# The opening reordered: norm_mix, the unit matrix and x's tiles loaded first, weight splits set among the operand's rows, the first block begun half by half

**Profile.** How to read it: one execution, slowest core, us unless ns; L and a number is a source line. 1 busy time by engine, 2 the same in 40 slices (tenths; PEclk the granted TensorE clock), 3 DMA queues, 4 the chain that set the end, 5 groups by cost and what they waited for, 6 DMA issues and landing times.

```text
span 2452.1 us, 42690 instructions
## 1 busy us (share of the span) xinstructions
PE 2372.6 (97%) x18594; PEld 2117.8 (86%) x18594; DVE 1380.0 (56%) x1988; ACT 1071.3 (44%) x1651; POOL 166.5 (7%) x204
## 2 busy tenths in 40 slices
PE   6999999999999999999999999999999999999895
PEld 6999999988887688988987987987987998989774
DVE  4468675665566445445544444444445565666666
ACT  5444444444444344344443443443444444544442
POOL 0010112211221000000000000000000000000001
PEclk9999999999999999999999999999999999999998
DMA  6545444434444475445655555555555556566543
GB/s 228 179 144 176 137 151 152 156 112 123 131 140 139 149 267 184 138 139 187 198 183 187 189 182 180 188 189 178 183 188 167 184 173 189 172 186 184 172 155 120
DMA packets 233335, 415.75 MB, mean 170 GB/s; under 512 B 28409, under 2 KB 49404, under 8 KB 231868
## 3 DMA queue, kind: packets, MB, share of 16 engines
q1 hardware_dynamic: 213708, 385.39, 49.2%
q10 hardware_dynamic: 19440, 27.64, 3.2%
HBM read 402.41 MB, written 18.44 MB: 172 GB/s over the span
## 4 chain that ended last, share of the span: by engine, by line
PE 90%; DVE 5%; ACT 3%; issue 1%; DMA 0%; SPq 0%; POOL 0%; ACTq 0%; DVEq 0%; POOLq 0%
PE bank L712 46%; PE bank L715 30%; ACT weights_head L672 2%; DVE weights_rest L679 2%; PE bank L1555 1%; PE bank L1565 1%; PE bank L1562 1%; PE bank L2005 1%; PE bank L1997 1%; PE bank L1882 1%; PE bank L1990 1%; PE bank L1264 1%; PE bank L1898 1%; PE bank L1258 1%; PE bank L1538 0%
## 5 line engine op out<-in xcount | busy, mean ns | idle before, releaser
L679 DVE TENSOR_TENSOR weights_rest<-weights_raw,weights_head 128x1024 fp32r<-128x1024 f32 (+1 forms) x696 | 851.6, 1225 | 844.2 <-ACT weights_head L672 834.8
L672 ACT ACTIVATE weights_head<-weights_raw 128x1024 fp32r<-128x1024 f32 (+1 forms) x696 | 735.0, 1057 | 1051.0 <-PE bank L712 558.2
L712 PE MATMUL bank<-operand_head,weights_head 128*128 128x256 f32 x1968 | 583.8, 297 | 5.1 <-DVE weights_rest L679 2.7
L712 PE MATMUL bank<-operand_rest,weights_head 128*128 128x256 f32 x1968 | 556.1, 283 | 0.0
L712 PE MATMUL bank<-operand_head,weights_rest 128*128 128x256 f32 x1968 | 555.7, 282 | 0.0
L712 PEld LDWEIGHTS bank<-operand_head,weights_head 128*128 128x128 f32 x1968 | 375.8, 191 | 27.6 <-issue 12.1
L712 PEld LDWEIGHTS bank<-operand_rest,weights_head 128*128 128x128 f32 x1968 | 376.4, 191 | 0.4
L712 PEld LDWEIGHTS bank<-operand_head,weights_rest 128*128 128x128 f32 x1968 | 376.0, 191 | 0.0
L712 PE MATMUL bank<-second_operand_head,weights_head 128*128 128x256 f32 x1280 | 360.9, 282 | 2.1 <-DVE h L764 1.3
L712 PE MATMUL bank<-second_operand_rest,weights_head 128*128 128x256 f32 x1280 | 358.0, 280 | 0.0
L712 PE MATMUL bank<-second_operand_head,weights_rest 128*128 128x256 f32 x1280 | 356.4, 278 | 0.0
(11 more groups left out here) (388 smaller groups left out, 2359.2 us busy)
## 6 DMA issues: line engine op xcount, KB each, us to landing
weights_raw<-in_w_in_dram SPq DMA_DIRECT2D x120, 1024.0 KB, 5.2
weights_raw<-in_mlp_w_up_dram SPq DMA_DIRECT2D x64, 1024.0 KB, 5.2
weights_raw<-in_mlp_w_down_dram SPq DMA_DIRECT2D x64, 1024.0 KB, 5.1
weights_raw<-in_w_out_dram SPq DMA_DIRECT2D x32, 1024.0 KB, 5.1
weights_raw<-in_xattn_wk_dram SPq DMA_DIRECT2D x16, 1024.0 KB, 6.3
weights_raw<-in_xattn_wv_dram SPq DMA_DIRECT2D x16, 1024.0 KB, 5.4
weights_raw<-in_xattn_wq_dram SPq DMA_DIRECT2D x16, 1024.0 KB, 5.1
weights_raw<-in_xattn_wo_dram SPq DMA_DIRECT2D x16, 1024.0 KB, 5.2
```

The costliest lines, as they stand in the source:

```text
L672: self.act.activation(head, raw, ACT.Copy).then_inc(self.head_made, 1)
L679: self.dve.tensor_tensor(rest, raw, head.bitcast(F32), ALU.subtract).then_inc(self.rest_made, 1)
L712: m = pe.matmul(bank[:, o:o + T], w[:, k, c * P:(c + 1) * P], x[:, kt, :], **kw)
```

**Starting point.**

| what | value |
|---|---|
| median of 3 runs | 2458.07 us |
| the profiled execution, its own time | 2453.44 us |
| its span | 2452.1 us |
| TensorE busy, whole span | 2372.6 us (97%) |
| VectorE, ScalarE, GpSimd busy | 1380.0, 1071.3, 166.5 us |
| TensorE busy, 0 to 31 us | 11.97 us of 31.00 |
| TensorE busy, 31 to 75 us | 43.94 us of 44.00 |
| TensorE busy, 75 to 300 us | 224.34 us of 225.00 |
| TensorE busy, 2270 to 2331 us | 54.39 us of 61.00 |
| TensorE busy, 2392 to 2452 us | 32.98 us of 60.00 |

**Task.**

```python
def first_block(x, mem, norm_mix, w_in, ...):
    ...
        xn = _rmsnorm(h, norm_mix[l])
        y = xn @ w_in[l]
        o_gdn = _gdn_group(y[..., :GDN_COLS], gdn_conv_w[l], gdn_A_log[l], gdn_dt_bias[l], gdn_norm_w[l])
        o_rwkv = _rwkv_group(y[..., GDN_COLS:], rwkv_mu[l], ...)
        mixed = jnp.concatenate([o_gdn, o_rwkv], axis=-1).astype(h.dtype)
        h = h + mixed @ w_out[l]
        h = h + _cross_attention(_rmsnorm(h, norm_xattn[l]), _rmsnorm(mem, norm_mem[l]), ...)
        hn = _rmsnorm(h, norm_mlp[l])
        h = h + jnp.square(jax.nn.relu(hn @ mlp_w_up[l])) @ mlp_w_down[l]
    return _rmsnorm(h, norm_final)

def second_block(x, w_in, w_out, t5_bias, na_rpb, ln_gain, ln_bias):
    ...  # one product, dilated attention and neighbourhood attention, one product, layer norm
```

**Change tried.** On SyncE the rows of norm_mix (into a tile of their own), the unit matrix (the first 128 columns of the constants) and x's two tiles are loaded first, then the first two weight loads, then the remaining constants, the parameter rows and the other weights. TensorE turns norm_mix alone, then six pairs, and begins the first block at once: each half waits for its own pair's rest; pairs 6 and 7 are turned ahead of halves 1 and 2, and the parameters' and the table's products stand ahead of half 3. On ScalarE and VectorE the four first weight splits lie between the pairs; copying the parameters and making the tables come after the rests. The order strings shift by a few places at the beginning of the mixers, and near the end of the attentions, where the last steps of a and c come a few pieces earlier. The rest of the strings is the same and is cut here.

```diff
@@ -182,33 +182,33 @@
...
-            "26bg17bg13b3r75br6br3br2br2br5brbrbr2br3br7brbr2brbr2brbrb2rbr2br2brbr3brbr3br5b2r24b2rb2r14br21br3b"
...
+            "28bg9bg14b3r83br6br3br2br2br5brbrbr2br3br7brbr2brbr2brbrb2rbr2br2brbr3brbr3br5b2r24b2rb2r14br21br3br"
...
-            "sk6sksk2g3srsgsr2sksk7sksk7sksks3rsrs4r2s3r2srkryskyrys2ysyrsyrys3rsr2sksk2ysr2ysysysysyr2sksky2rsrs"
...
+            "3sk2sk3s2k2gsrsgsr4sksk7sksk7sksks3rsrs4r2s3r2srkryskyrys2ysyrsyrys3rsr2sksk2ysr2ysysysysyr2sksky2rs"
...
-            "4sk4sgrsr2srgsrgsrg19srsrs6rs5rs5rs4rsrsyr2ys2ysyrsyrsyrsrs2rs2rsrysyrysyrysyry2sy2rs2rs2rsry3r2syry"
...
+            "8skg2rsrgsrgrg22srsrs6rs5rs5rs4rsrsyr2ys2ysyrsyrsyrsrs2rs2rsrysyrysyrysyry2sy2rs2rs2rsry3r2syrysysys"
...
@@ -220,16 +220,16 @@
...
-            "a3ba2b2a31bcbc2bc9b2a2ba46bca8bcbc2b2c5ba3ba2b2a15bc2bc2bc5b2aba48b"
+            "a3ba2b2a31bcbc2bc9b2a2ba46bca8bcbc2b2c5ba3ba2b2a13bcbcbc3ba2baba52b"
...
-            "cs2csas2asa3s2k2sc2scs2csaskask2a15skskcscs2csas2asa3s5kcsc2scscasa2s2ask20s"
+            "cs2csas2asa3s2k2sc2scs2csaskask2a15skskcscs2csas2asa3s5kcscs2casasasask22s"
...
-            "csas2asa3s2ks2kcscsc2s2cs2ascas2a2sa6s2k9s2cs2csas2asa3s2ks2kc3k2cscascsasas2ksaca2sa3s2k6s2k6s3k2s3"
-            "ksks3ks9k"
+            "csas2asa3s2ks2kcscsc2s2cs2ascas2a2sa6s2k9s2cs2csas2asa3s2ks2kc3k2cscacasasacsas2ksa5s2k6s2k6s3k2s3ks"
+            "ks3ks9k"
...
@@ -527,8 +527,9 @@
             nc.alloc_semaphore("weights_" + x) for x in ("head_made", "rest_made", "used", "bank0_made"))
         self.bank_read = [nc.alloc_semaphore(f"product_bank{g}_read") for g in range(2)]
 
-        self.x_in, self.c_in, self.rows_in, self.tables_in = (
-            arrivals(x + "_arrived") for x in ("x", "constants", "rows", "tables"))
+        self.x_in = [arrivals(f"x{t}_arrived") for t in range(NT)]
+        self.first_in, self.c_in, self.rows_in, self.tables_in = (
+            arrivals(x + "_arrived") for x in ("first", "constants", "rows", "tables"))
         self.tables_out, self.copied = arrivals("tables_stored"), arrivals("tables_copied")
         self.y_sem = [arrivals(f"silu_stored{c}") for c in range(4)]
         self.mem_in = arrivals("mem_arrived")
@@ -541,8 +542,8 @@
         self.stored = arrivals("out_stored")
 
         self.zeroed = marks("memory_set", "rows", "half")
-        self.turned = marks("parameters_turned", "rows")
-        self.par_in = marks("parameters_kept", "par")
+        self.turned = marks("parameters_turned", "mix", "rows")
+        self.par_in = marks("parameters_kept", "mix", "par")
 
         self.n_act = marks("norm_scalar", "sq0", "sq1", *(f"h{i}" for i in range(8)))
         self.n_pool = marks("norm_gpsimd", "mean", "rstd")
@@ -774,6 +775,8 @@
         for t in range(NT):
             if t:
                 self.act.wait_ge(*self.n_act.at("sq0", u))
+            if u == 0:
+                self.act.wait_ge(self.x_in[t].sem, 16)
             self.act.activation(self.junk[:, :], x[:, t, :], ACT.Square, accum_out=self.ss[:, t:t + 1]) \
                 .then_inc(*self.n_act.inc(f"sq{t}", u))
 
@@ -791,42 +794,36 @@
             i = self.dve.tensor_scalar(self.diag[:, t, :], self.c("ident"), self.rstd[:, t:t + 1], None, ALU.mult)
         i.then_inc(*self.n_dve.inc("scale", u))
 
-    def tensor_turn(self, u, x):
-
-        self.pe.wait_ge(*self.n_dve.at("scale", u))
-        for pair in range(KT // 2):
-            bank = self.ps[2 + pair % 6]
-            if pair == 5:
-
-                self.pe.wait_ge(*self.tab_dve.at("t5"))
-            if pair >= 6:
-                self.pe.wait_ge(*self.n_dve.at(f"r{pair - 6}", u))
-            for c in range(2):
-                for t in range(NT):
-                    ct = 2 * pair + c
-                    m = self.pe.matmul(bank[:, c * T + t * P:c * T + (t + 1) * P], x[:, t, ct * P:(ct + 1) * P],
-                                       self.diag[:, t, :], start=True, stop=True)
-            m.then_inc(*self.n_pe.inc(f"t{pair}", u))
-
-    def scalar_heads(self, u, gain):
-        for pair in range(KT // 2):
-            self.act.wait_ge(*self.n_pe.at(f"t{pair}", u))
-            for c in range(2):
+    def tensor_turn(self, pair):
+
+        V, bank = self.n_dve, self.ps[2 + pair % 6]
+        if pair == 0:
+            self.pe.wait_ge(*V.at("scale"))
+        if pair >= 6:
+            self.pe.wait_ge(*V.at(f"r{pair - 6}"))
+        for c in range(2):
+            for t in range(NT):
                 ct = 2 * pair + c
-                i = self.act.activation(self.operand[0][:, ct, :], self.ps[2 + pair % 6][:, c * T:(c + 1) * T], ACT.Copy,
-                                        scale=self.pcol(gain, ct))
-            i.then_inc(*self.n_act.inc(f"h{pair}", u))
-
-    def vector_rests(self, u, gain):
-        for pair in range(KT // 2):
-            self.dve.wait_ge(*self.n_act.at(f"h{pair}", u))
-            for c in range(2):
-                ct = 2 * pair + c
-                src = self.ps[2 + pair % 6][:, c * T:(c + 1) * T]
-                out, h = self.operand[1][:, ct, :], self.operand[0][:, ct, :].bitcast(F32)
-                i = self.dve.scalar_tensor_tensor(out=out, in0=src, scalar=self.pcol(gain, ct), in1=h, op0=ALU.mult,
-                                                  op1=ALU.subtract)
-            i.then_inc(*self.n_dve.inc(f"r{pair}", u))
+                m = self.pe.matmul(bank[:, c * T + t * P:c * T + (t + 1) * P], self.x_nat[:, t, ct * P:(ct + 1) * P],
+                                   self.diag[:, t, :], start=True, stop=True)
+        m.then_inc(*self.n_pe.inc(f"t{pair}"))
+
+    def scalar_heads(self, pair):
+        self.act.wait_ge(*self.n_pe.at(f"t{pair}"))
+        for c in range(2):
+            ct = 2 * pair + c
+            i = self.act.activation(self.operand[0][:, ct, :], self.ps[2 + pair % 6][:, c * T:(c + 1) * T], ACT.Copy,
+                                    scale=self.mix_gain[:, ct:ct + 1])
+        i.then_inc(*self.n_act.inc(f"h{pair}"))
+
+    def vector_rests(self, pair):
+        self.dve.wait_ge(*self.n_act.at(f"h{pair}"))
+        for c in range(2):
+            ct = 2 * pair + c
+            i = self.dve.scalar_tensor_tensor(out=self.operand[1][:, ct, :], in0=self.ps[2 + pair % 6][:, c * T:(c + 1) * T],
+                                              scalar=self.mix_gain[:, ct:ct + 1], in1=self.operand[0][:, ct, :].bitcast(F32),
+                                              op0=ALU.mult, op1=ALU.subtract)
+        i.then_inc(*self.n_dve.inc(f"r{pair}"))
 
 
 
@@ -2207,8 +2204,13 @@
 
     def sync_program(self):
         sp, t = self.sp, self.t
-        sp.dma_start(self.x_nat[:, :, :], self.x_tok).then_inc(*self.x_in.inc())
-        sp.dma_start(self.cst[:, :], t["consts"]).then_inc(*self.c_in.inc())
+        at, n = PAR["norm_mix"]
+        sp.dma_start(self.mix_rows[:, :], t["norm_mix"][0].rearrange("(n c) -> n c", c=P)).then_inc(*self.first_in.inc())
+        sp.dma_start(self.cst[:, 0:P], t["consts"][:, 0:P]).then_inc(*self.first_in.inc())
+        for i in range(NT):
+            sp.dma_start(self.x_nat[:, i, :], self.x_tok[:, i, :]).then_inc(*self.x_in[i].inc())
+        run(self.sync_stream(0, 2))
+        sp.dma_start(self.cst[:, P:], t["consts"][:, P:]).then_inc(*self.c_in.inc())
         sp.wait_ge(*self.zeroed.at("rows"))
         rows = self.rows
         for name, (at, n) in PAR.items():
@@ -2230,7 +2232,7 @@
         sp.dma_start(self.a_dt[:, 0, :], t["gdn_A_log"][0].partition_broadcast(P)).then_inc(*self.rows_in.inc())
         sp.dma_start(self.a_dt[:, 1, :], t["gdn_dt_bias"][0].partition_broadcast(P)).then_inc(*self.rows_in.inc())
         around = BLOCKS[B_IN2].half // 2
-        run(self.sync_stream(0, around))
+        run(self.sync_stream(2, around))
         walk(ORDER["attention"]["sync"], w=self.sync_stream(around, HALVES // 2), a=self.first_pairs(self.sync_pair),
              c=self.second_pairs(self.sync_pair))
         for i in range(NT):
@@ -2242,13 +2244,13 @@
 
     def tensor_program(self):
         pe = self.pe
-        pe.wait_ge(self.rows_in.sem, 16 * (len(PAR) + 3))
-        pe.wait_ge(self.c_in.sem, 16)
-        for a in range(2):
-            m = pe.transpose(self.ps[2][:, a * P:(a + 1) * P], self.rows[:, a, :], self.c("ident"))
-        m.then_inc(*self.turned.inc("rows"))
-        self.tensor_tables()
-        self.tensor_turn(0, self.x_nat)
+        pe.wait_ge(self.first_in.sem, 32)
+        pe.transpose(self.ps[3][:, 0:KT], self.mix_rows[:, :], self.c("ident")[0:KT, 0:KT]).then_inc(*self.turned.inc("mix"))
+        for pair in range(6):
+            if pair == 1:
+
+                pe.wait_ge(*self.par_in.at("mix"))
+            self.tensor_turn(pair)
         walk(ORDER["mixers"]["tensor"], b=self.tensor_stream(), g=self.tensor_heads(), r=self.tensor_pairs())
         follow = lambda u, c: {2: lambda: self.tensor_follow(u, c)} if c >= 0 else {}
         for c in range(4):
@@ -2273,14 +2275,25 @@
```

(77 more changed lines are left out.)

**Effect.** Run time stayed within half a per cent, up by 0.36%.

The kernel became slower: 2466.72 us (median of 6 runs, 2464.42 to 2466.91) against 2457.65 us for the kernel before (6 runs, 2455.46 to 2460.05), a ratio of 1.0036 with a 95% interval of 1.0023 to 1.0049. The forecast was 2452.4 us, between 2448.5 and 2456.

A forecast was written before the change was run, and what follows sets the result against it. A chain of arrivals and small steps holds TensorE back in the opening; from the first product on TensorE is the bound. Sum: 2458.1 - 5.5 + 0.3 - 0.5, about 2452.4 us, 8 times in 10 between 2448.5 and 2456.

The forecast's parts named there:

- The start of the turn and of the first block: Opening: power ready at 13.8 us, turn at 14.3, 4.5 us earlier; six pairs take 7.5; first half begins at about 21.8.
- The end of the first block: Opening, first block: ends near 42.3 us instead of 47.8, 5.5 us gained, with two turned pairs (1.7 us) inside it.
- The parameter rows arriving too late: First block: weights loaded ahead push these rows far beyond 30 us, TensorE waits; with attention waits about 2464 us; slower: 0.04.
- Less 0.3 for new waits: Opening: 0.3 us taken off the 5.5 us gained by the end of the first block, for new waits.
- Later work hides none of this, since TensorE stays nearly full: After the first block: the opening's gain of 5.5 us, less 0.3, lasts, as TensorE stays nearly full.
- The attention's order, 0.5 us of gain: End of the kernel: TensorE waits 8.4 us for attention rows; the last pairs' steps move a few pieces earlier, gaining 0.5 us.

**Why the prediction was wrong.**

It forecast 2452.4 us, faster by 0.2%, and the kernel came out 0.36% slower (2466.72 us against 2457.65 us). The main cause of the measured outcome is not in the opening: the change's new tile of 64 bytes in each partition moved the second operand by 64 bytes, and TensorE's products that read it run slower there. (The second operand is the turned and split input that the cross attention's queries and the MLP multiply with their weights; it has tiles of its own, taken behind the new one.) A run of 768 of them takes 92.39 us instead of 90.70 us. An unused tile of 64 bytes just ahead of the second operand, in the kernel before and with no other edit, made it slower by 13 us (2467.86 us against 2454.91 us). The same tile just behind the second operand did nothing (2455.51 us). And the change with its new tile taken behind all others, so that the second operand stays in place, took 2453.96 us against 2456.36 us for the kernel before. That is inside the forecast's range, 2448.5 to 2456, but a gain of 2.4 us and not of 5.7.

Point by point:

- **The start of the turn and of the first block: right.** The sum had the second square wait for the second tile of x, the power that gives the row norms ready at 13.8 us, the turn at 14.3 and the first half of the first block at 21.8. The trace has the power ready at 12.83 (12.12 + 0.71), the turn at 13.48 and the first half at 21.73. The square of x's second tile began at 9.66 instead of the 10.5 that was allowed, and the six pairs took 8.25 us instead of 7.5: 25 of their 48 products started 0.21 us apart before the pace rose to 0.11, and in the kernel before only 12 did. The two misses nearly cancel.
- **The end of the first block: right.** Forecast near 42.3, measured 42.45, where the kernel before was at 47.8. The two turned pairs took 0.89 us each, as summed (1.7 us for both).
- **The parameter rows arriving too late (the strongest way to the other side): did not happen.** Their products began at 29.96, straight behind the third half. That way named a time near the measured one, 2464 us, by luck: the late rows were not there, and the new waits on the attention's scores came to 1.4 us in that trace (2.9 us against 1.5), not several.
- **"Less 0.3 for new waits": mis-sized.** One wait alone, at the start of the second block, is 2.08 us: TensorE needs ScalarE's copy of the first block's result 5 us sooner than before, and the copy ended only at 44.38. ScalarE's squares of mem (4 us) and three weight heads stand in front of it, and the changed order string sets the third head there, which itself has to wait for the end of the first block. Smaller waits follow: 0.3 us for the gates' scalars and 0.4 us for another product bank that ScalarE reads. Of the 5.35 us the opening kept 2.34 us in this pair of traces, and the difference is the same at 89 and at 944 us.
- **"Later work hides none of this, since TensorE stays nearly full": the step that failed.** It is true that nothing hid the gain: with the second operand in its old place the opening's gain is 2.49 us at 175 us and 2.42 us at 2018 us in the trace, and the medians differ by as much (ratio 0.9991, 0.9982 to 1.0001, so at the edge of what they separate). But the step took an equal number of products for equal time. The sum has no term for the new tile and gives no reason for leaving it out; what lies behind the tile in memory was not asked. The MLP reads the second operand in four long runs of products: the first went from 83.98 to 86.36 us and each of the other three from 90.42 to 92.11 us (first to last start), 2.38 + 3 x 1.69 = 7.45 us. The queries' products of the cross attention lost 2.2 us. A whole quarter of the MLP, from the start of one run to the start of the next, went from 182.70 to 184.68 us, so its other products lost 1.98 - 1.69 = 0.29 us, four times. That makes 10.8 us in the traces. The two unused tiles that moved the second operand by 64 bytes cost 12.3 and 13.0 us in the medians; where the other 1.5 to 2.2 us arise is not shown.
- **The attention's order, 0.5 us of gain: wrong, but small.** The 8.4 us of waits for the attention rows stayed as they were, and TensorE has a new wait on the attention's scores, from 2250 us on 0.8 us in the trace of the change as it was and 1.8 us with the second operand back in its place. The times show neither gain nor loss: with the second operand in its old place the kernel took 2453.80 us with the attention's old order strings and 2453.96 us with the new ones.

The Trainium skill, "SBUF — State Buffer", section "Operand start alignment", says that an operand must start at a multiple of its element size, and adds that this is about legality, not speed, and that its runs timed nothing. All placements here keep that rule, and the traces show that speed is a separate matter: 118.1 ns a product in one legal place and 120.3 ns in another, 64 bytes further.

What stays open is why the place matters. The second operand 128 bytes further gave 2461.21 us against 2456.36 us, with runs of 768 products between 90.07 and 91.10 us from first to last start, so neither the place within 128 bytes nor a mere distance from the old place decides. With the unused tile behind the second operand the same runs took 89.57 us instead of 90.42, so what lies behind it has a small effect too. Moving the weights' heads and rests against the operand was not tried.

**What to carry to other kernels.**

Where a kernel is bound by long runs of equal products, a new small tile belongs behind all the others, or the tiles that the products read are pinned: 64 bytes cost 0.5% here, more than twice the 5.5 us that the change was forecast to gain. When a kernel loses time far from the edit, subtract the starts of a repeated instruction in order; a drift without waits, as here, points to the pace of the instructions, and so to their operands and addresses as well as to the schedule. A run with only a dummy tile in the kernel before tells placement from order.

**What the runs showed of the hardware that was not expected.**

The pace of products changed with the place of the operand that they read: 117.0 ns from start to start for the products with the second operand's head in the old place, 120.7 ns 64 bytes further, 118.7 ns 128 bytes further; with the operand's rest it was 118.2, 118.6 and 118.7 ns. The slow place is regular: in the three kernels with the second operand 64 bytes further, all nine runs of 768 products took 92.11 us from first to last start.

The kernel's last stretch and its opening vary between executions of the same instructions: in the kernel before and its four copies with an unused tile the first weight rest began between 29.2 and 31.1 us, weight rest 24 between 89.0 and 92.3 us, and from rest 576 to the last it took 399.4 us in the trace of the kernel before and 401.8 to 402.7 us in the copies. In the three traces with the changed opening rest 24 began between 86.6 and 86.7 us. So the opening's gain is 2.3 to 5.8 us by the pair of traces that is taken, and needs the medians (2453.96 against 2456.36 us) beside it.
